# Token-block sums in PSUM, reordered, and a rewoven end of the feed-forward in a two-layer encoder

### What is the reference?

```python
D_MODEL, SEQ, DEPTH, D_FF = 1024, 256, 2, 2816      # two sequences of 256 tokens

def encoder_layer(x, ...):
    h = rmsnorm(x, norm_mix)
    ...                                   # gated linear attention and Hyena groups, w_out
    x = x + jnp.einsum('bte,ed->btd', jnp.concatenate([o_gla, o_hy], axis=-1), w_out)
    h = rmsnorm(x, norm_ffn)
    ff = jax.nn.silu(h @ w_gate) * (h @ w_up)
    return x + ff @ w_down
```

### What does the change do?

The sums s2 and s1 are written over the tokens' own PSUM banks (rows_of) and no longer to SBUF. VectorE makes s3 and s2 of both blocks first, then s2's rests, then s1 and its rests, then s4; ScalarE rounds in that order. m6 of unit 1 comes before m5 of unit 0. The last two units are interleaved (CLOSING), and ScalarE rounds the first two w_down tiles between the copies of the last unit. The weight sums of unit 2, which reuse the banks, wait for the rests of s1 and the sums s4.

```diff
@@ -123,12 +123,15 @@
 
 
 
-OPENING = (("m1", 0), ("m2", 0), ("m1", 1), ("m2", 1), ("m1", 2), ("m2", 2), ("m6", 0), ("m5", 0), ("m6", 1), ("m7", 0),
+OPENING = (("m1", 0), ("m2", 0), ("m1", 1), ("m2", 1), ("m1", 2), ("m2", 2), ("m6", 0), ("m6", 1), ("m5", 0), ("m7", 0),
            ("m7", 1), ("m4", 0), ("m3", 0), ("m4", 1), ("m5", 1), ("m6", 2), ("m3", 1))
 EARLY = 2
 ITEMS = OPENING + tuple((m, p + d) for p in range(EARLY, FT)
                         for m, d in (("m6", 0), ("m5", 0), ("m7", 0), ("m1", 1), ("m2", 1), ("m4", 0), ("m3", 0))
                         if p + d < FT and (m, p + d) != OPENING[-2])
+LAST = FT - 1
+CLOSING = (("m6", LAST), ("m3", LAST - 1), ("m7", LAST), ("m5", LAST), ("m4", LAST), ("m3", LAST))
+ITEMS = ITEMS[:-len(CLOSING)] + CLOSING
 N_ITEMS = len(ITEMS)
 NUMBER = {item: j for j, item in enumerate(ITEMS)}
 ASIDE_ITEMS = 4
@@ -300,8 +303,7 @@
         m1_of = sb("m1_of", 3 * SEQ, at=high_at)[:, :].rearrange("p (r t) -> p r t", r=3)
         up2 = sb("up2", 2 * SEQ, at=query_at)[:, :].rearrange("p (r t) -> p r t", r=2)
         s_raw_at = mix + 8 * 4 * TOK
-        s3_raw, s2_raw, s1_raw = (sb(f"s{n}_raw", 4 * SEQ, at=s_raw_at + 16 * SEQ * i)[:, :].rearrange("p (k t) -> p k t", k=4)
-                                  for i, n in enumerate((3, 2, 1)))
+        s3_raw = sb("s3_raw", 4 * SEQ, at=s_raw_at)[:, :].rearrange("p (k t) -> p k t", k=4)
         sum_hi = sb("sum_hi", 3 * 4 * SEQ, F32R, at=vt_at)[:, :].rearrange("p (n k t) -> p n k t", n=3, k=4)
         sum_lo = sb("sum_lo", 3 * 4 * SEQ, F32R, at=vt_at + 48 * SEQ)[:, :].rearrange("p (n k t) -> p n k t", n=3, k=4)
         assert vt_at + 96 * SEQ == u_at
@@ -381,6 +383,9 @@
 
         def fourth(p):
             return ps[:, fourth_bank(p), FIRST]
+
+        def rows_of(tt, n):
+            return ps[:, OUT_BANKS[tt][n], :].rearrange("p (k t) -> p k t", k=4)
 
         def net_bank(L, n):
             return 6 + n if L == 0 else SPARE
@@ -726,6 +731,7 @@
                 act.wait_ge(s_half[raw_room(p), 0], half_value(L, p))
                 if p == EARLY:
                     act.wait_ge(slo_v.sem, slo_v.at(L, 5))
+                    act.wait_ge(ssum.sem, ssum.at(L, 7))
                 else:
                     act.wait_ge(item_lo_v.sem, item_lo_v.at(L, REST_RANK[NUMBER["m7", p - 1]]))
                 nc.scalar.activation(ps[:, 1, :], raws[raw_room(p)][:, 1], ACT.Copy).then_inc(upc.sem, 1)
@@ -757,32 +763,32 @@
                 hi_item(L, 7)
                 copy_m1(L, 0)
                 hi_item(L, 8)
+                sum_round(L, sum_hi[:, 1, :, 0:P], rows_of(2, 0), 2)
                 hi_item(L, 9)
                 last_rows_hi(L, 3)
-                sum_round(L, sum_hi[:, 1, :, 0:P], s2_raw[:, :, 0:P], 2)
-                sum_round(L, sum_hi[:, 0, :, 0:P], s1_raw[:, :, 0:P], 3)
                 sum_round(L, h_hi[:, 0:4, tok(2)], s3_raw[:, :, 0:P], 1)
-                sum_round(L, sum_hi[:, 2, :, 0:P], s4_raw[:, :, 0:P], 4)
+                sum_round(L, sum_hi[:, 1, :, P:SEQ], rows_of(3, 0), 4)
                 copy_m1(L, 1)
-                sum_round(L, sum_hi[:, 1, :, P:SEQ], s2_raw[:, :, P:SEQ], 6)
-                sum_round(L, sum_hi[:, 0, :, P:SEQ], s1_raw[:, :, P:SEQ], 7)
-                sum_round(L, h_hi[:, 0:4, tok(3)], s3_raw[:, :, P:SEQ], 5)
+                sum_round(L, h_hi[:, 0:4, tok(3)], s3_raw[:, :, P:SEQ], 3)
                 hi_item(L, 10)
                 copy_m1(L, 2)
                 hi_item(L, 11)
-                sum_round(L, sum_hi[:, 2, :, P:SEQ], s4_raw[:, :, P:SEQ], 8)
+                sum_round(L, sum_hi[:, 0, :, 0:P], rows_of(2, 1), 5)
+                sum_round(L, sum_hi[:, 0, :, P:SEQ], rows_of(3, 1), 6)
                 copy_u2(L, 0)
                 hi_item(L, 12)
+                copy_u2(L, 1)
                 hi_item(L, 13)
+                sum_round(L, sum_hi[:, 2, :, 0:P], s4_raw[:, :, 0:P], 7)
+                sum_round(L, sum_hi[:, 2, :, P:SEQ], s4_raw[:, :, P:SEQ], 8)
+                hi_item(L, 14)
                 copy_up(L, 2)
-                copy_u2(L, 1)
-                hi_item(L, 14)
-                for p in range(3):
-                    silu_first(L, p)
                 copy_u3(L, 0)
                 hi_item(L, 15)
                 copy_u3(L, 1)
                 hi_item(L, 16)
+                for p in range(3):
+                    silu_first(L, p)
                 silu_second(L, 0)
                 hi_item(L, 17)
                 hi_item(L, 18)
@@ -1080,16 +1086,23 @@
                 hi_unit(L * UNITS + U_OUT + 7)
                 norm_ffn(L)
                 for p in range(EARLY, FT):
+                    if p == LAST:
+                        hi_item(L, NUMBER["m4", p])
+                        hi_item(L, NUMBER["m3", p])
+                        copy_u2(L, p)
+                        hi_unit(L * UNITS + U_DOWN)
+                        copy_u3(L, p)
+                        hi_unit(L * UNITS + U_DOWN + 1)
+                        silu_second(L, p)
+                        continue
                     copy_u2(L, p)
                     hi_item(L, NUMBER["m4", p])
-                    hi_item(L, NUMBER["m3", p])
-                    if p + 1 < FT:
-                        hi_item(L, NUMBER["m6", p + 1])
+                    for m, q in (("m3", p), ("m6", p + 1)) if p + 1 < LAST else (("m6", LAST), ("m3", p)):
+                        hi_item(L, NUMBER[m, q])
                     copy_u3(L, p)
-                    if p + 1 < FT:
-                        hi_item(L, NUMBER["m5", p + 1])
-                        hi_item(L, NUMBER["m7", p + 1])
-                        copy_m1(L, p + 1)
+                    for m in ("m5", "m7") if p + 1 < LAST else ("m7", "m5"):
+                        hi_item(L, NUMBER[m, p + 1])
+                    copy_m1(L, p + 1)
                     if L + 1 < DEPTH and p == F_NET1 + 1:
                         sine_of(L + 1, 0, hid1, FFN_HY)
                     if L + 1 < DEPTH and p == F_NET2 + 1:
@@ -1097,15 +1110,12 @@
                     if p + 2 < FT:
                         hi_item(L, NUMBER["m1", p + 2])
                         copy_up(L, p + 2)
-                    if p + 1 < FT:
-                        silu_first(L, p + 1)
+                    silu_first(L, p + 1)
                     if p + 2 < FT:
                         hi_item(L, NUMBER["m2", p + 2])
                     silu_second(L, p)
                     if 3 <= p < 7:
                         hid_round(L, p - 3)
-                hi_unit(L * UNITS + U_DOWN)
-                hi_unit(L * UNITS + U_DOWN + 1)
                 for f in range(FT - 2):
                     hi_unit(L * UNITS + U_DOWN + f + 2)
                     if f + 4 < FT:
@@ -1206,11 +1216,11 @@
                     lo_unit(L * UNITS + U_OUT + k)
                 for j in range(4, 10):
                     lo_item(L, j)
-                sum_rest(L, 2, 5, h_lo[:, 0:4], s3_raw, h_hi[:, 0:4], 2)
-                sum_rest(L, 3, 9, h_lo[:, 0:4], s3_raw, h_hi[:, 0:4], 2)
+                sum_rest(L, 2, 4, h_lo[:, 0:4], s3_raw, h_hi[:, 0:4], 2)
+                sum_rest(L, 3, 6, h_lo[:, 0:4], s3_raw, h_hi[:, 0:4], 2)
                 lo_item(L, 10)
                 lo_item(L, 11)
-                sum_rest(L, 2, 6, sum_lo[:, 2], s4_raw, sum_hi[:, 2], 0)
+                sum_rest(L, 2, 9, sum_lo[:, 2], s4_raw, sum_hi[:, 2], 0)
                 sum_rest(L, 3, 10, sum_lo[:, 2], s4_raw, sum_hi[:, 2], 0)
                 for j in range(12, N_ITEMS):
                     if not rest_on_vector(j):
@@ -1293,6 +1303,7 @@
                     v.wait_ge(s_half[raw_room(p), n], half_value(L, p))
                 if p == EARLY:
                     v.wait_ge(slo_v.sem, slo_v.at(L, 6))
+                    v.wait_ge(ssum.sem, ssum.at(L, 8))
                 else:
                     v.wait_ge(item_lo_v.sem, item_lo_v.at(L, REST_RANK[NUMBER["m4", p - 1]]))
                 v.wait_ge(upc.sem, upc.at(L, p - EARLY + 1))
@@ -1336,27 +1347,28 @@
 
             def first_sums(L, tt):
 
-                b, own = 2 * L + 1, slice(P * (tt - 2), P * (tt - 2) + P)
-                upper, lower = (ps[:, OUT_BANKS[tt][n], :].rearrange("p (k t) -> p k t", k=4) for n in range(2))
-                done = 4 * (tt - 2)
+                b, own, done = 2 * L + 1, slice(P * (tt - 2), P * (tt - 2) + P), 2 * (tt - 2)
                 v.wait_ge(xt.sem, xt.at(b, 2 * tt + 2))
-                v.wait_ge(shi.sem, shi.at(L, tt - 1))
-                nc.vector.tensor_tensor(s3_raw[:, :, own], keep[:, 0:4, own], upper, ALU.subtract).then_inc(ssum.sem, 1)
+                v.wait_ge(shi.sem, shi.at(L, 1 if tt == 2 else 3))
+                nc.vector.tensor_tensor(s3_raw[:, :, own], keep[:, 0:4, own], rows_of(tt, 0), ALU.subtract).then_inc(ssum.sem, 1)
                 v.wait_ge(ssum.sem, ssum.at(L, done + 1))
-                nc.vector.tensor_tensor(s2_raw[:, :, own], lower, s3_raw[:, :, own], ALU.subtract).then_inc(ssum.sem, 1)
```

(48 more changed lines are left out.)

### What does the profiler show before the change?

How to read it: one execution, slowest core, us unless ns; L and a number is a source line. 1 busy time by engine, 2 the same in 40 slices (tenths; PEclk the granted TensorE clock), 3 DMA queues, 4 the chain that set the end, 5 groups by cost and what they waited for, 6 DMA issues and landing times.

```text
span 1299.2 us, 23268 instructions
## 1 busy us (share of the span) xinstructions
PE 1242.4 (96%) x9184; PEld 1071.8 (82%) x9184; DVE 732.8 (56%) x1129; ACT 681.8 (52%) x1340; POOL 652.9 (50%) x455
## 2 busy tenths in 40 slices
PE   5989999998999999999999999999989999999997
PEld 4657877878989888978877777778889999997885
DVE  5865766678677677600046555674877767760003
ACT  5756655447555444532247665654566655553223
POOL 2664752557443333276635767527374433327661
PEclk9999999999999999999999999999999999999999
DMA  5211112232222222232222211122213322323322
GB/s 223 82 66 50 61 55 66 68 143 83 100 84 87 92 98 81 82 114 97 97 81 66 82 53 63 50 82 97 98 52 113 114 99 98 102 95 114 98 97 81
DMA packets 31211, 115.76 MB, mean 89 GB/s; under 512 B 3456, under 2 KB 3712, under 8 KB 30720
## 3 DMA queue, kind: packets, MB, share of 16 engines
q1 hardware_dynamic: 31104, 114.29, 25.7%
HBM read 112.18 MB, written 2.10 MB: 88 GB/s over the span
## 4 chain that ended last, share of the span: by engine, by line
PE 80%; DVE 9%; ACT 4%; issue 3%; POOL 2%; DMA 1%; SPq 0%; POOLq 0%; DVEq 0%; ACTq 0%
PE ps L1877 10%; PE ps L1880 10%; PE ps L1879 10%; PE ps L1740 6%; PE ps L1760 6%; PE ps L1759 6%; PE ps L1762 6%; PE ps L1742 5%; PE ps L1741 5%; PE ps L2034 2%; PE ps L2020 2%; PE ps L1756 2%; PE ps L1751 2%; PE ps L1753 2%; POOL w_lo L1127 2%
## 5 line engine op out<-in xcount | busy, mean ns | idle before, releaser
L1127 POOL TENSOR_TENSOR w_lo<-w_raw,w_hi 128x1024 fp32r<-128x1024 f32 x108 | 265.9, 2464 | 300.7 <-ACT w_hi L662 227.1
L662 ACT ACTIVATE w_hi<-w_raw 128x1024 fp32r<-128x1024 f32 x108 | 113.6, 1055 | 182.4 <-PE ps L1762 157.6
L1877 PE MATMUL ps<-h_hi,w_hi 128*128 128x256 f32 x672 | 191.4, 285 | 13.5 <-ACT u L722 13.5
L1879 PE MATMUL ps<-h_lo,w_hi 128*128 128x256 f32 x672 | 190.6, 284 | 0.0
L1880 PE MATMUL ps<-h_hi,w_lo 128*128 128x256 f32 x672 | 190.6, 284 | 0.0
L1740 PE MATMUL ps<-h_hi,w_hi 128*128 128x512 f32 (+1 forms) x392 | 165.7, 423 | 2.7 <-POOL w_lo L1127 1.1
L1132 POOL TENSOR_TENSOR w_lo<-u,w_hi 128x512 fp32r<-128x512 f32 x68 | 89.7, 1320 | 139.1 <-ACT w_hi L648 139.1
L1132 POOL TENSOR_TENSOR w_lo<-w_raw,w_hi 128x512 fp32r<-128x512 f32 x60 | 77.5, 1292 | 159.0 <-ACT w_hi L648 159.0
L1877 PE MATMUL ps<-sum_hi,w_hi 128*128 128x256 f32 x528 | 151.8, 288 | 5.5 <-issue 4.8
L1742 PE MATMUL ps<-h_hi,w_lo 128*128 128x512 f32 (+1 forms) x392 | 152.4, 389 | 0.0
L1741 PE MATMUL ps<-h_lo,w_hi 128*128 128x512 f32 (+1 forms) x392 | 151.8, 387 | 0.0
(11 more groups left out here) (264 smaller groups left out, 2828.7 us busy)
## 6 DMA issues: line engine op xcount, KB each, us to landing
w_raw<-in_units SPq DMA_DIRECT2D x110, 512.0 KB, 3.5
u<-in_pairs SPq DMA_DIRECT2D x44, 512.0 KB, 3.6
w_raw<-in_pairs SPq DMA_DIRECT2D x40, 512.0 KB, 3.9
gain<-in_gain SPq DMA_DIRECT2D x5, 512.0 KB, 4.7
par<-in_par SPq DMA_DIRECT2D x2, 1118.5 KB, 9.5
x<-in_x SPq DMA_DIRECT2D x4, 512.0 KB, 7.7
spec<-in_pairs SPq DMA_DIRECT2D x4, 512.0 KB, 5.1
out_y<-x SPq DMA_DIRECT2D x4, 512.0 KB, 2.6
```

The costliest lines, as they stand in the source:

```text
L662: nc.scalar.activation(w_tile(g, 0), w_raw[:, g % RAW], ACT.Copy).then_inc(s_hi, 1)
L1127: nc.gpsimd.tensor_tensor(w_tile(g, 1), w_raw[:, g % RAW], w_tile(g, 0).bitcast(F32), ALU.subtract).then_inc(s_lo, 1)
L1877: nc.tensor.matmul(out, hi[:, cols], factor[m][0][:, k], start=start and k == 0, stop=False, skip_group_check=True)
L1879: nc.tensor.matmul(out, hi[:, cols], factor[m][1][:, k], start=False, stop=False, skip_group_check=True)
```

### How long did it take before?

| | |
|---|---|
| median of 3 runs | 1301.39 us (1301.33 to 1302.41) |
| profiled execution | 1301.02 us, span 1299.2 us |
| TensorE matmul busy | 1242.4 us, 96% |
| VectorE busy | 732.8 us, 56% |
| ScalarE busy | 681.8 us, 52% |
| GpSimd busy | 652.9 us, 50% |
| chain that ended last | TensorE 80%, VectorE 9%, ScalarE 4%, issue 3%, GpSimd 2% |

### Did it help?

The kernel now needs 0.77% less time.

The changed kernel took 1291.53 us (median of 4 runs, 1291.27 to 1292.26) against 1301.6 us for the kernel before on the same chip (1301.33 to 1302.41): a ratio of 0.9923, with a 95% interval of 0.9905 to 0.994. The profiled execution took 1292.26 us, its span is 1290.4 us.

What follows compares the result with a forecast made beforehand. TensorE was taken to bound the kernel; openings and closings put 3.25 + 1.7 + 4.48 + 3.03 = 12.5 us at stake, less 2.4 that stay: 10.1 us gained, 1291.5 us, range 1288.3 to 1296.5.

Steps and rivals of the forecast that it cites:

- the two openings of the feed-forward: Where each layer's seven products open: TensorE idles 3.25 us in layer 1 and 4.48 us in layer 2.
- 1.2 us of waiting in each layer: TensorE waiting that stays in each opening: rests of s1 come near 310.2 us, needed at 309.4, plus the silu wait.
- the 0.3 us forecast for the silu: Opening of the feed-forward: m5 of unit 1 waits some 0.3 us for the silu.
- the forecast's terms: For the openings: 3.25 + 1.7 + 4.48 us at stake, of which 2.4 us stay.
- The stretch at a lowered clock behind the first wait: Layer 1's opening, 309 to 314 us: granted clock 0.66, costing an estimated 1.7 us, which the change removes.
- The closings: After the last pair of units: idle 1.19 us (518 to 521) and 1.84 us (1163 to 1172), nearly all 3 us removed.
- The strongest way to slower: Banks 0, 1, 6 hold sums late, unit 2's column sums wait, TensorE stalls some 3 us per layer: 1304 us; slower 0.03.

### Why was the prediction right?

**The main cause.** The forecast was a gain of about 10 us, and the kernel gained 10.1. Some 8 us of it come from the two openings of the feed-forward, where TensorE had waited for VectorE's sums of token blocks (2.41 us before the first product that needs s2). The sums s1 and s4, with all operands in SBUF, were slowed by GpSimd's work on SBUF beside them, to 1.26 to 1.77 us each in layer 1, and so was one of the four rests. With s2 and s1 in PSUM each sum and each rest takes 0.64 to 0.70 us, and the new order puts the rests of s2, which the next product needs, ahead of s1 and s4. With s2 and s1 put back into SBUF and the order kept, the kernel took 1299.85 us against 1301.47 before; with PSUM kept and the old order 1295.29 us. The table gives the time from the first product of a layer's feed-forward to a mark behind its opening: in layer 1 the next layer's filter net, in layer 2 the first product with w_down (229.75 is the 229.46 us of the kernel before plus 0.29 for the changed end of the units, which the other three have).

| s2 and s1 in | order | layer 1 | layer 2 |
|---|---|---|---|
| SBUF | old | 70.09 us | 229.75 us |
| SBUF | new | 70.05 us | 228.97 us |
| PSUM | old | 67.63 us | 227.30 us |
| PSUM | new | 66.03 us | 225.66 us |

PSUM is the larger part, some 2.5 us a layer. The order gives 1.6 us more with it; without it, nothing in layer 1 and 0.8 us in layer 2. In layer 1 TensorE's clock fell in the opening of both SBUF kernels and of neither PSUM kernel.

That GpSimd is the brake, and not SBUF as such, is read from equal instructions beside a busy and an idle GpSimd. With the sums in SBUF in the new order, two of them took 2.55 us while GpSimd worked, and two others, also of SBUF alone, 1.28 us while it was idle. The four rests of the kernel before show it too (VectorE: the first three, then the third and fourth; GpSimd beside them):

```profile
307.65 1.88 DVE L1359 TENSOR_TENSOR sum_lo<-s_raw,sum_hi 128x512 fp32r<-128x512 f32 x3
308.86 2.37 DVE L1359 TENSOR_TENSOR sum_lo<-s_raw,sum_hi 128x512 fp32r<-128x512 f32 x2
```

```profile
305.90 1.28 POOL L1140 TENSOR_TENSOR h_lo<-s_raw,h_hi 128x512 fp32r<-128x512 f32 x1
308.99 1.69 POOL L1140 TENSOR_TENSOR h_lo<-s_raw,h_hi 128x512 fp32r<-128x512 f32 x1 [1.81 <-ACT h_hi L704]
```

The three that began while GpSimd was idle took 0.68 us each (each begins just before the one ahead ends), though ScalarE worked from 307.8 to 310.2 us; the fourth, from 309.46 us on, took 1.77. GpSimd's instruction that began during the third took 1.69 us in place of 1.28, and the fourth rest ended 0.55 us after it, as if the two took turns. No run moved GpSimd's work itself, so its part rests on these durations. The Trainium skill, SBUF — State Buffer, section "Who interferes with whom", states that a VectorE instruction with two SBUF inputs contends with a GpSimd instruction that reads SBUF, and that one with at most one SBUF input, outside the two-port modes, does not; the traces agree, with 0.64 us for rests with one operand in PSUM beside a busy GpSimd and, with the sums in SBUF in the new order, about 1.2 us for rests without.

**What stays in the openings.** The forecast left 1.2 us of waiting in each layer; it is 0.70 in layer 1 and 0.68 in layer 2: 0.27 us for the rests of s1 (put at 0.8), and 0.43 us for GpSimd's rest of a weight half, in the place of the 0.3 us forecast for the silu. The openings gained 4.06 us in layer 1 and, with the end of the units left as it was, 4.09 us in layer 2: 8.15 us, where the forecast's terms come to 7.0. The stretch at a lowered clock behind the first wait was put at 1.7 us; the gain in layer 1 less the waits saved there (3.23 - 0.70 = 2.53) leaves 1.53 for it.

**The closings: the step that was wrong.** The ends of the 22 units were to give nearly all of 3.0 us, 1.19 of it in layer 1 from a stretch at 518 to 521 us. That stretch lies in unit 18, whose wait of 1.18 us also stands in units 12, 14 and 16, and the change leaves all four as they were. The units of layer 1 end near 552 us and not near 524; there TensorE waited 0.56 us for the copied product u3 and 1.2 us for w_down, as in layer 2. So 3.5 us were at stake in the two layers, and by the traces the closing gave 2.5. With it undone the kernel took 1293.03 us, 1.5 above the changed one; with only the rounding of the w_down tiles put back late, 1294.81 us. By the traces the sooner rounding wins 1.8 us a layer and the interleaving of the last two units loses 0.5 a layer: m6 of unit 21 comes straight behind m4 of unit 20 and waits 1.1 us for its gate, which VectorE makes behind the rests and the fourth sum; that was not in the forecast. The two misses, 0.5 us too much here and 1.1 too little in the openings, nearly cancel; that the total agrees to 0.1 us is luck.

**The strongest way to slower**, that banks full of sums would hold up unit 2, did not come: its column sums begin at 313.4 us in layer 1, earlier than before (315.5).

**What the forecast left out: the clock behind the opening.** The changed kernel's profiled execution lost 1.33 us of the gain between units 5 and 10, which the change doesn't touch. TensorE waits 2.21 us there in both kernels. TensorE from 370 to 383 and from 405 to 420 us (length, busy, granted clock, DMA share, GB/s), before:

```profile
370.00:383.00 13.00, 9.86 (x71) 0.87 0.24 83
405.00:420.00 15.00, 12.79 (x106) 1.00 0.21 72
```

after:

```profile
370.00:383.00 13.00, 9.86 (x71) 0.87 0.20 72
405.00:420.00 15.00, 12.79 (x95) 0.89 0.25 82
```

In the second stretch the same busy time holds 11 matmuls fewer at a granted clock of 0.89 (0.50 from 410 to 413 us, 1.2 GHz in place of 2.4); 15 of them take 0.41 us in place of 0.28. Openings and closings gained 10.65 us by the traces; less these 1.33 and the 0.60 by which the profiled execution of the changed kernel came later to its first feed-forward, that leaves 8.7, and the two spans differ by 8.8. The medians differ by 10.1, 1.3 more: the profiled execution of the kernel before lies 0.58 us under its median, that of the changed kernel 0.73 us above. Why they lie so is open. The mean granted clock is on record for every execution, and it is 0.996 in both profiled ones, in all four of the changed kernel and in 13 of 17 more of the kernel before. Those 13 took 1300.65 to 1303.95 us, two at 0.999 took 1300.5 and 1300.6, and the slowest, at 0.992, 1306.7, so the clock is part of the scatter and not all.

### What carries over to other kernels?

When VectorE is late and GpSimd works beside it, look at the durations of equal instructions with both operands in SBUF and with one in PSUM, and beside a busy and an idle GpSimd, one by one and not by their mean; where they differ by a factor of two, a PSUM bank that is no longer needed is a better home for an intermediate than SBUF. Then order the chain by what the next product needs, which paid most here once the instructions were short (1.6 us a layer, against 0 and 0.8). Before pricing a stretch as the end of a stage, find the first instruction of the next stage in the trace: an idle gap that looks like an ending can belong to any unit. Compare executions at the same mean granted clock before taking a difference of 1 to 3 us from medians.

### What did the runs show of the hardware?

TensorE's clock did not fall after every wait of the same length. In the feed-forwards of the six profiles it fell (from 2.4 to 1.2 GHz) after the 3.15 us wait in unit 6 in all six, after the 2.21 us wait in unit 9 in four of six, after a 2.41 us wait in layer 1's opening but not after the same wait in layer 2's (the kernel before), after a 2.61 us wait in layer 1 but not in layer 2 (the sums put back into SBUF, in the new order), and after no wait of 1.65 us or less there. A fall slowed 13 to 15 matmuls and cost about 1.3 to 1.5 us. So a saved wait of over 2 us was worth its length and sometimes half as much again (2.41 us and 1.53 in the opening of layer 1). A wait that stays can cost more in one execution than in another: the 2.21 us in unit 9 cost 1.33 us more in the changed kernel's profile than in that of the kernel before. With only the rounding of the w_down tiles put back late, three executions at a mean granted clock of 0.996 took 1296.0 to 1296.2 us, and three at 0.998 and 0.999 took 1293.2 to 1293.6.
